# Where the transposes of the probabilities stand in a round, and the order of the last FFN group

## The diff under test

In a round of the attention stage the order of the three steps becomes `turn`, `pv`, `qk`. In the last FFN group `d3` is moved to the place that it has in every other group, between `u4` and `u5`, and takes the other pair of PSUM banks. The first four final tiles are then made in two phases: three of the four chunks of the contraction for all four tiles, in four pairs of banks, then the fourth chunk for all four. The transposes of the convolution's tail rows move from ahead of the final tiles to behind tile 4, and the transposes of the output tiles 0 to 6 are issued behind tiles 4 to 7.

```diff
-SEQ_LAST = ("u0", "u1", "d0", "u2", "d1", "u3", "d2", "u4", "u5", "u6", "u7", "d3", "e0", "e1", "e2", "e3")
+SEQ_LAST = SEQ + ("e0", "e1", "e2", "e3")
...
+    Y_AFTER = {4: [0], 5: [1, 2], 6: [3, 4], 7: [5, 6], **{e: [e - 1] for e in range(8, 15)}, 15: [14, 15]}
...
+    def end_bank(e):
+
+        return (4, 6, 0, 2)[e] if e < 4 else 4 + 2 * (e % 2)
...
-            for part, at in ((pv, AHEAD + 5), (turn, AHEAD + 3), (qk, AHEAD)):
+            for part, at in ((turn, AHEAD + 3), (pv, AHEAD + 5), (qk, AHEAD)):
...
+        def end_mm(e, rows):
+
+            for c in rows:
+                for kind, (w, x) in enumerate(((whi, g_hi), (whi, g_lo), (wlo, g_hi))):
+                    for h in range(2):
+                        mm = nc.tensor.matmul(ps[:, end_bank(e) + h, 0:NH], w[:, e % 4, c, :], x[:, h, E_SLOT[c], :],
+                                              start=(kind == 0 and c == 0), stop=(kind == 2 and c == 3))
+            return mm
+
+        def first_end(q0, ev, read):
+
+            for e in range(4):
+                pe.wait_ge(w_lo, q0 + (e + 1))
+                if e < 2:
+                    pe.wait_ge(s("d_ev"), ev + e)
+                else:
+                    pe.wait_ge(z_free, read + e)
+                if e == 0:
+                    pe.wait_ge(s("g_lo"), (NG - 1) * 6 + 3)
+                end_mm(e, range(3))
+            pe.wait_ge(s("g_lo"), (NG - 1) * 6 + 4)
+            for e in range(4):
+                end_mm(e, (3,)).then_inc(w_used, 1)
...
-            pe.wait_ge(z_free, U_FFN + 8 * NG + 2)
-            pe.wait_ge(s("d_ev"), EV_GRP * (NG - 2) + EV_0 + PIECES * 3 + 4)
+            pe.wait_ge(s("d_add"), 2 + 4)
...
-        turn_tail()
-        pe.wait_ge(s("d_ev"), ev0 + EV_GRP - 1)
-        for m in range(GC):
-            for k in down_mm(l0 + LL_AT["e0"] + 4 * m, 4 * m):
-                if m == 0 and k == 0:
-                    pe.wait_ge(s("d_ev"), ev0 + EV_GRP)
-                if 4 * m + k >= 1:
-                    turn_y(4 * m + k - 1)
-        turn_y(15)
+        first_end(l0 + LL_AT["e0"], ev0 + EV_GRP - 1, use0 + 9 - 2)
+        for e in range(4, 16):
+            pe.wait_ge(w_lo, l0 + LL_AT["e0"] + (e + 1))
+            pe.wait_ge(s("d_add"), e - 1 if e < 6 else e + 1)
+            end_mm(e, range(4)).then_inc(w_used, 1)
+            if e == 4:
+                turn_tail()
+            for dt in Y_AFTER[e]:
+                turn_y(dt)
...
+            products(3)
             if ends:
+                last_lo(0)
+                last_lo(1)
                 read_unit(5)
                 gate_of(2)
+                last_lo(2)
                 read_unit(6)
-                sums_of(3)
                 conv(n0 + 3, 0, 3)
                 read_unit(7)
-                products(3, {0: lambda: conv(n0 + 3, 1, 3), 1: lambda: gate(n0 + 3, 3), 2: lambda: last_lo(0),
-                             3: lambda: last_lo(1), 4: lambda: last_lo(2), 5: lambda: last_lo(3)})
+                conv(n0 + 3, 1, 3)
+                gate(n0 + 3, 3)
+                last_lo(3)
                 return told[0]
```

More of the change, by code:

```diff
@@ L253, in hybrid_layer, with down_bank @@
     E_SLOT = [0, 4, 3, 5]
-    def down_bank(m, p, last=False):
-        return BANKS[0 if last and m == 3 else m % 2][p]
+    Y_AFTER = {4: [0], 5: [1, 2], 6: [3, 4], 7: [5, 6], **{e: [e - 1] for e in range(8, 15)}, 15: [14, 15]}
+    def down_bank(m, p):
+        return BANKS[m % 2][p]
+    def end_bank(e):
+        return (4, 6, 0, 2)[e] if e < 4 else 4 + 2 * (e % 2)
     def raw_block(slot, r, k):
@@ L1010, in _ @@
             if name[0] == "d":
[L1011 to L1014, removed]
+                down_unit(u % 2, q0 + QL_AT[name], l0 + LL_AT[name], ev0 + PIECES * u, use0 + u + 3, use0 + u + 4)
+                pe.wait_ge(s("d_ev"), ev0 + PIECES * u + 5)
             else:
                 up_unit(u, l0 + LL_AT[name], use0 + u + 1)
-        turn_tail()
-        pe.wait_ge(s("d_ev"), ev0 + EV_GRP - 1)
-        for m in range(GC):
-            for k in down_mm(l0 + LL_AT["e0"] + 4 * m, 4 * m):
-                if m == 0 and k == 0:
-                    pe.wait_ge(s("d_ev"), ev0 + EV_GRP)
-                if 4 * m + k >= 1:
-                    turn_y(4 * m + k - 1)
-        turn_y(15)
+        first_end(l0 + LL_AT["e0"], ev0 + EV_GRP - 1, use0 + 9 - 2)
[7 more added lines that the diff above has]
+                turn_y(dt)
     @block.scalar
@@ L1390, in ffn_group_act @@
                        (4, 4): [(start_g, 1, 1)], (6, 4): [(silu, 1, 1)], (7, 0): [(start_a, 1, 1)],
-                       (9, 0): [(start_g, 2, 2)], (10, 0): [(start_a, 2, 2)], (10, 1): [(silu, 2, 2)],
-                       (11, 1): [(start_g, 3, 3)], (11, 3): [(silu, 3, 3)], (11, 4): [(start_a, 3, 3), (last_hi, 0, 0)],
-                       (11, 5): [(last_hi, 1, 1)], (11, 6): [(last_hi, 2, 2)], (12, 0): [(last_hi, 3, 3)]}
+                       (9, 0): [(start_g, 2, 2)], (9, 3): [(last_hi, 0, 0)], (10, 0): [(last_hi, 1, 1)],
+                       (11, 0): [(start_a, 2, 2)], (11, 1): [(silu, 2, 2)], (11, 2): [(last_hi, 2, 2)],
+                       (11, 3): [(start_g, 3, 3)], (12, 2): [(silu, 3, 3)], (12, 3): [(start_a, 3, 3), (last_hi, 3, 3)]}
             else:
@@ L1415, in ffn_group_act @@
                     at_piece += 1
-                    if ends and (u, k) == (12, 1):
+                    if ends and (u, k) == (13, 3):
                         read_tail()
@@ L1832, in down_tiles, with take_product @@
             return xT[:, 4 * m:4 * m + 4, :].rearrange("p (g r) (h n) -> p g r h n", r=2, h=2)[:, :, r, h, :]
-        def take_product(q, ev, m, p, last):
+        def take_product(q, ev, m, p):
             dve.wait_ge(w_used, q + (p + 5))
@@ L1838, in take_product @@
                 dve.wait_ge(s("d_ev"), ev + p)
-            bank = down_bank(m, p, last)
+            bank = down_bank(m, p)
             src = pair(bank)
@@ L1875, in ffn_group_dve, with products @@
             seq = SEQ_LAST if ends else SEQ
-            def products(m, between={}):
+            def products(m):
                 for p in range(PIECES):
-                    take_product(q0 + q_at[f"d{m}"], ev0 + PIECES * m, m, p, ends)
-                    if p in between:
-                        between[p]()
+                    take_product(q0 + q_at[f"d{m}"], ev0 + PIECES * m, m, p)
             def sums_of(m):
@@ L1986, in ffn_group_dve @@
             products(2)
-            if not ends:
-                sums_of(3)
+            sums_of(3)
             conv(n0 + 1, 1, 1)
@@ L1991, in ffn_group_dve @@
             read_unit(4)
+            products(3)
             if ends:
+                last_lo(0)
+                last_lo(1)
                 read_unit(5)
                 gate_of(2)
+                last_lo(2)
                 read_unit(6)
-                sums_of(3)
                 conv(n0 + 3, 0, 3)
                 read_unit(7)
-                products(3, {0: lambda: conv(n0 + 3, 1, 3), 1: lambda: gate(n0 + 3, 3), 2: lambda: last_lo(0),
-                             3: lambda: last_lo(1), 4: lambda: last_lo(2), 5: lambda: last_lo(3)})
+                conv(n0 + 3, 1, 3)
+                gate(n0 + 3, 3)
+                last_lo(3)
                 return told[0]
-            products(3)
             split_of(0)
@@ L2030, in _ @@
             x2 = halves(xT[:, e, :])
[L2031 to L2034, removed]
+            tt(x2, pair(end_bank(e)), x2, add).then_inc(s("d_add"), 1)
+            for dt in Y_AFTER.get(e, []):
+                read_y(dve, dt)
     @block.gpsimd
```

## The computation

```python
def sink_attn(q, k, v, bias, valid, sink):
    s = einsum('...qhgd,...shd->...hgqs', q, k) * (B_HEAD_DIM ** -0.5) + bias
    s = where(valid, s, NEG_INF)
    mx = maximum(max(s), sink)
    p = exp(s - mx)
    p = p / (sum(p) + exp(sink - mx))
    return einsum('...hgqs,...shd->...qhgd', p, v)

x += concat(A, B, C) @ w_out          # B is the attention
z  = rmsnorm(x) @ w_up                # (520, 2048) @ (2048, 11264)
zc = conv_b + sum(zp[:, j:j + T] * conv_w[j] for j in range(3))
g, a = split(zc, 2)
x += (silu(g) * a) @ w_down           # (520, 5632) @ (5632, 2048)
```

## Where the time went without the edit

| | before |
|---|---|
| time, median of 3 | 2178.19 us |
| profiled execution | 2178.05 us, span 2176.3 us |
| TensorE matmuls (PE) | 2158.2 us busy, 99% |
| TensorE weight loads (PEld) | 2103.5 us, 97% |
| VectorE (DVE) | 1332.7 us, 61% |
| GpSimd (POOL) | 1141.8 us, 52% |
| ScalarE (ACT) | 818.3 us, 38% |
| mean DMA rate | 98 GB/s |
| granted TensorE clock | 0.998 |

### One profiled run, no edit

One profiled execution on the slowest core, in us unless ns is written; L12 is line 12 of the kernel. 1 busy time (PEld: TensorE's weight loads), 2 busy tenths in 40 slices (PEclk: granted clock), 3 DMA queues, 4 the chain that ended last, 5 costly groups with the idle time before them and its releaser, 6 DMA issues.

```text
span 2176.3 us, 45539 instructions
## 1 busy us (share of the span) xinstructions
PE 2158.2 (99%) x17888; PEld 2103.5 (97%) x17888; DVE 1332.7 (61%) x1879; ACT 818.3 (38%) x1391; POOL 1141.8 (52%) x861
## 2 busy tenths in 40 slices
PE   8999999999999999999999999999999999999999
PEld 7999988988899999999999999999999999999999
DVE  5112456266534477586785767767677676867765
ACT  5223442355444333333333333333333333333331
POOL 3443333332244457576565765756666575665652
PEclk9999999999999999999999999999999999999999
DMA  7533233752132423323233333332423333333323
GB/s 242 118 96 78 61 78 78 131 152 64 55 97 64 115 80 115 99 87 107 77 96 98 96 98 96 94 96 83 115 77 109 85 96 98 96 96 93 103 81 123
DMA packets 325112, 213.66 MB, mean 98 GB/s; under 512 B 12760, under 2 KB 299473, under 8 KB 324113
## 3 DMA queue, kind: packets, MB, share of 16 engines
q1 hardware_dynamic: 322153, 211.28, 34.6%
q10 hardware_dynamic: 2880, 1.26, 0.3%
HBM read 201.38 MB, written 11.49 MB: 98 GB/s over the span
## 4 chain that ended last, share of the span: by engine, by line
PE 92%; issue 3%; POOL 2%; ACT 1%; DVE 1%; DMA 1%; SPq 0%; POOLq 0%; ACTq 0%; DVEq 0%
PE ps L509 57%; PE ps L916 18%; PE ps L794 8%; PE ps L896 2%; POOL wlo L2073 1%; PE ps L834 1%; PE ps L854 1%; PE ps L844 1%; DMA xtok<-in_x_prompt 1%; PE ps L635 0%; ACT act_hi L1068 0%; PE ps L475 0%; POOL wlo L2064 0%; PE ps L992 0%; PE ps L645 0%
## 5 line engine op out<-in xcount | busy, mean ns | idle before, releaser
L2104 POOL TENSOR_TENSOR wlo<-raw,whi 128x512 fp32r<-128x512 f32 x336 | 467.0, 1397 | 357.0 <-ACT whi L1037 345.3
L1037 ACT ACTIVATE whi<-raw 128x512 fp32r<-128x512 f32 x552 | 340.5, 629 | 725.7 <-PE ps L509 472.7
L2073 POOL TENSOR_TENSOR wlo<-raw,whi 128x512 fp32r<-128x512 f32 x200 | 259.7, 1301 | 441.6 <-ACT whi L1037 441.5
L509 PE MATMUL ps<-h_hi,whi 128*128 128x260 f32 x2816 | 395.6, 283 | 0.0
L509 PE MATMUL ps<-h_lo,whi 128*128 128x260 f32 x2816 | 393.8, 282 | 0.0
L509 PE MATMUL ps<-h_hi,wlo 128*128 128x260 f32 x2816 | 393.2, 282 | 0.0
L509 PEld LDWEIGHTS ps<-h_hi,whi 128*128 128x128 f32 x2816 | 360.9, 188 | 0.4
L509 PEld LDWEIGHTS ps<-h_lo,whi 128*128 128x128 f32 x2816 | 360.8, 188 | 0.0
L509 PEld LDWEIGHTS ps<-h_hi,wlo 128*128 128x128 f32 x2816 | 360.5, 188 | 0.0
L2112 POOL TENSOR_TENSOR wlo<-sums,whi 128x512 fp32r<-128x512 f32 x160 | 214.8, 1343 | 160.7 <-ACT whi L1358 155.9
L1358 ACT ACTIVATE whi<-sums 128x512 fp32r<-128x512 f32 x160 | 101.2, 632 | 269.5 <-PE ps L509 256.7
(11 more groups left out here) (368 smaller groups left out, 3055.6 us busy)
## 6 DMA issues: line engine op xcount, KB each, us to landing
raw<-in_w_up SPq DMA_DIRECT2D x88, 1024.0 KB, 5.8
raw<-in_w_down SPq DMA_DIRECT2D x44, 1024.0 KB, 5.0
raw<-in_w_in SPq DMA_DIRECT2D x30, 1024.0 KB, 5.7
raw<-in_w_out SPq DMA_DIRECT2D x64, 256.0 KB, 3.8
x_spill<-xT SPq DMA_DIRECT2D x1, 4160.0 KB, 16.1
xtok<-in_x_prompt SPq DMA_DIRECT2D x4, 1024.0 KB, 8.5
out_y_prompt<-ytok SPq DMA_DIRECT2D x3, 1024.0 KB
xT<-x_spill SPq DMA_DIRECT2D x1, 2860.0 KB, 9.4
```

The source lines that it names most:

```text
L509: mm = nc.tensor.matmul(ps[:, bank + h, 0:NH], w[:, k, c, :], x[:, 4 * c + k, h * NH:(h + 1) * NH], start=(k == 0 and kind == 0 and c == 0 ...
L1037: nc.scalar.activation(whi[:, k, :, :], rawq(k, slot), ACT.Copy)\
L2073: nc.gpsimd.tensor_tensor(wlo[:, k, :, :], rawq(k, u), whi[:, k, :, :].bitcast(F32), ALU.subtract).then_inc(w_lo, 1)
L2104: nc.gpsimd.tensor_tensor(wlo[:, k, :, :], rawq(k, u % 2), whi[:, k, :, :].bitcast(F32), ALU.subtract).then_inc(w_lo, 1)
```

## A guess before measuring

TensorE, busy 99% of the span, was taken to bound both stages, so only its pauses could be won: 2178.2 - 4.8 (attention rounds) - 1.1 (last group) = 2172.3 us, range 2169.0 to 2176.5.

## On the chip

The kernel needs nearly the same time, 0.25% less.

The changed kernel took 2173.16 us (median of 10 runs, 2172.07 to 2174.65) where the kernel before took 2178.22 us (median of 10, 2176.96 to 2181.1). The ratio is 0.9975, with a 95% interval of 0.9966 to 0.9983: faster by 5.06 us.

A forecast was written before the change was run, and what follows sets the result against it.

The forecast's parts named there:

- The attention term: Attention rounds: with turn first, one of four weight-shape changes vanishes, some 0.2 us in each of 24 rounds, minus 4.8 us.
- the waits of turn: Attention rounds: whatever turn has to wait for is long satisfied, so moving it first adds no wait; no size given.
- its way to slower: Attention rounds: pv ends later; if qk were held back 0.4 us in each of 32, about 2186 us; chance of slower 0.04.
- The term of the last group: Last FFN group and final tiles: waits of 2.6 us go, about 1.4 us of new wait comes, net minus 1.1 us.
- The pauses that go: At the end: d3 behind u7 waited 1.1 us, the first final tile 1.5 us; both go, 2.6 us in sum.
- The new wait before tile 4: Final tiles: VectorE adds qacc for 3.49 us and tile 0 for 0.7, the second phase covers 2.9: about 1.4 us.
- The cover: Final tiles, first phase: chunk 3 ready 8 to 9 us after u7, just covered by 72 matmuls, 8.7 us.

## Review

### Why the total held and its two terms did not

**The main cause.** TensorE does the same work in both kernels, 99% of the span, and the change takes pauses away in two places. The larger one is the end: with the last down unit d3 in its usual place and the first four final tiles in two phases (and the transposes moved with them), and the attention round left as it was, the stretch from the attention stage's end to the last final tile fell from 1480.1 to 1476.8 us, 3.3 us. The order of the attention round alone took its stage from 247.1 to 245.4 us, 1.7 us. Together 5.0 us, and the medians fell by 5.06 us, from 2178.22 to 2173.16 us.

**What held.** The prediction said that only pauses of TensorE could be won, that a change between full, half-width and half-height weights costs some 0.2 us, and that one of them goes when turn (the transposes of the probabilities) stands first, right behind the output projection's matmuls (dense). The trace has 0.19 us less between dense work and the step behind it. The Trainium skill, in "TensorEngine Tiling (Array Packing)", section Key Properties, says that "Changing tiling mode (not just tile) drains the TensorE"; the trace agrees in that the weight loads pause 0.14 to 0.33 us at each change of shape in the round shown, and not between dense and turn. The forecast total, 2172.3 us, was 0.9 us off, but that is luck: two errors of opposite sign, 3.1 and 2.2 us, cancelled in it.

**The attention term, minus 4.8 us forecast, minus 1.7 us measured.** This is the step that failed. It took 24 rounds at 0.2 us each, and the sentence under it, that the waits of turn are long satisfied, was read from rounds with dense work in front. By the kernel it is 25 rounds that have turn, pv (probabilities times values) and dense work just ahead, and in three of them the number of shape changes stays the same. The starts of the dense steps in both traces give the account:
- In 17 rounds the gain is 0.15 us, not 0.2: 2.5 us. Turn's weight loads start earlier, but its first matmul now starts 0.11 us behind its load (502.99 against 502.88) where before it started with it (504.59), so a part of the early load is lost. That it waits there for the dense matmuls ahead of it is the likely reading and was not tested.
- Three rounds at the end have no qk (the scores); there the number of shape changes is the same in both orders, and they lose 0.15 us together.
- The five pairs made of a round without dense work and the next lose 0.6 us together instead of winning. In them a chain through ScalarE and VectorE bounds the rounds. The transposes of the next round need the PSUM bank that ScalarE is still copying from: turn's loads stood idle before them for 0.54 us on average. And pv, with VectorE's read of its result, now ends later in the round, so that VectorE's copy of 128x2 elements falls behind the start of GpSimd's split (the subtraction that makes the low part of a weight tile). Before the change the copy took 0.16 us in three of the five such rounds, after it 0.80 to 0.98 us in all five, and the scores behind it are late. Those three pairs are the ones that lose, 0.2 us each; the other two, where the copy had been slow before (1.18 and 1.24 us), neither lose nor win.

2.5 - 0.15 - 0.6 is 1.75 us. That both waits are at work was shown by taking them away: with pv first again behind such rounds the stage stayed at 245.4 us, with the small copy issued early and turn first throughout it took 244.7 us, with both 243.7 us, and the kernel with both took 2171.5 us.

The prediction had named the later end of pv as its way to slower, at 0.4 us in each of 32 rounds. The mechanism was real, but it cost anything only in the five pairs, as elsewhere some 2.9 us of dense matmuls (24 at 0.12 us) cover it.

That the small copy and the split disturb each other is shown by the times: 0.74 to 1.24 us where the split had started 0.06 to 0.55 us earlier, 0.16 or 0.17 us otherwise. Each slow copy ended within 0.03 us of the split's end. The Trainium skill, in "SBUF — State Buffer", section Who interferes with whom, says that a VectorE copy in a two-port mode and a GpSimd instruction exclude each other for the whole instruction, whoever starts first; the trace agrees in that the copy beside a split of 1.3 us lasts until the split ends and the one that starts 0.12 us ahead of it is short. Which mode the copy ran in no run shows.

**The term of the last group, minus 1.1 us forecast, minus 3.3 us measured.** Both parts were mis-sized.
- The pauses that go were put at 2.6 us, the idle times that the profile lists by line. From the starts of the instructions the same three pauses make 3.1 us: 1.05 and 0.37 us inside d3, and 1.64 us before the first final tile. In all, 3.5 us went. The final tiles began at 2116.42 us before and at 2109.41 after, 7.0 us earlier; less the 2.7 us by which all of the FFN stood earlier and the 0.9 us of the tail transposes that moved behind, that is 3.5 us with unrounded starts.
- The new wait before tile 4 was put at 1.4 us, from 3.49 us for VectorE's three additions of qacc. That time came from a stretch in which GpSimd was splitting weights (2.9 of 3.5 us). In the new order GpSimd is idle for 8.15 us there, since its next weights wait for the first tiles, and the three additions took 1.92 us; in the next such place, with GpSimd at work, the same three took 4.50 us. What is left is a pause of 0.2 us, for GpSimd's first split, and 3.5 - 0.2 is the 3.3 us measured. So the moved output transposes gave or cost next to nothing: from its first matmul to its last, the stretch of the final tiles takes 1.0 us more in the new order, and the tail transposes and this pause account for that.
- The cover was judged rightly: the last gated chunk was ready 7.1 us after the first final tile began, and the first phase of 72 matmuls covers 8.65 us. Without the phases TensorE waited 4.9 us, its granted clock fell to half within the wait, and the kernel took 2180.51 us.

Three of the prediction's figures also don't follow from its own terms, each by little. 3.49 + 0.7 - 2.9 is 1.3 us of new wait and not 1.4; 2.6 less 1.4 is 1.2 us net and not 1.1; and 0.4 us in each of 32 rounds on top of 2172.3 us gives 2185.1 us and not 2186.

### What to carry to other kernels

Where an engine is busy 99% of the time, list the rounds in which its usual cover is missing before multiplying a gain by the number of rounds: five rounds here, with the rounds behind them, took back a quarter of what the others gave. A duration read beside another engine's work is a duration of that pair; when a change moves the one against the other, ask anew for both, down to a copy of two columns. A stage can be compared to 0.1 us between two traces by the starts of its first and last instruction, where whole executions differ by 2 to 4 us for reasons that lie ahead of it.

### What the runs showed of the hardware

- A VectorE copy of 128x2 elements took 0.16 us alone and up to 1.24 us beside a GpSimd subtraction of 128x512; three additions of 128x520 with both inputs in SBUF took 1.92 us with GpSimd idle and 4.50 us with it at work.
- In and behind a pause of 4.9 us in an otherwise full stretch, TensorE's granted clock averaged 0.57 and then 0.75 over 5 us each, against 1.00 after that; the matmuls between were at the lower level of 1.2 GHz, 0.217 us apart instead of 0.12. The pause of 1.45 us before the final tiles of the kernel before left it at 1.00.
- With the same code in front, the first dense load came between 441.2 and 445.1 us; the later it came, the lower the granted clock of 400 to 450 us (0.99 at 441.2, 0.95 at 445.1). In the kernel before it was 0.50 from 395.9 to 402.7, although TensorE shows as busy throughout; the fall came amid 64 matmuls of a single column each, which began at 392.7. The first dense load came latest, at 445.1, in the kernel with the last group alone changed, where the clock had fallen earlier too (0.91 in 160 to 180 us and 0.89 in 255 to 270, against 1.00 in the changed kernel). Why it falls more often in some executions of the same code stays open.
